# Gate weights one block later, a low part ahead of the third scan, value loads on SyncE

## The chip, the cores and the metric

The kernel runs on all 8 cores of one Trainium2 chip, each with its own program data and no exchange between them. The time is that of the slowest core, in device microseconds (us). Engines: TensorE (PE in the profile), VectorE (DVE), ScalarE (ACT), GpSimd (POOL) and SyncE (SP), which here only issues DMAs. They run independently and meet through counting semaphores.

## What is computed

One decoder layer over 1024 tokens of width 1024. The reference, cut to the part that the change touches:

```python
h = _rmsnorm(x, g_mix[l])
u = h @ w_in[l]
q, k, v, og, gk_lr, xr, xg = jnp.split(u, offsets, axis=-1)
glog = jax.nn.log_sigmoid(gk_lr @ w_gk[l] + b_gk[l]) / GLA_GATE_NORMALIZER   # gk_lr: 16 columns
o = _gla(qh, kh, vh, gh)                        # gated linear attention, 4 heads
xc = _causal_dwconv(xr, conv_lru_w[l], conv_lru_b[l])
hr = _rglru(xc, ...)                            # a = exp(-8 r softplus(-lam)), linear recurrence
x = x + concat(y_gla, hr * gelu(xg)) @ w_mix_out[l]
# then cross-attention over 256 memory tokens, and a gated feed-forward with a convolution
```

## The kernel before

**Tiling.** Each core computes 128 output tokens. For the two recurrences it works through the whole window of 1024 tokens that ends with its own. Channels lie on partitions; the contraction over 1024 input channels runs in KT = 8 blocks of 128. Weights come as 512 KB slots (128 x 1024 float32) from one stream; SyncE issues their loads in the order of the list `ORDER`, each when its buffer is free. `raw_own` has five such buffers; `raw_h` (four, laid over the upper blocks of the activations), `raw_early` and `raw_gla` become free later.

**Split products.** Where precision matters a matrix product is made of three: high part times high part, high times low, low times high. A *high part* is a rounding copy (`w_hi`, `a_hi`, by ScalarE or GpSimd), a *low part* is the difference raw - high (`w_lo`, `a_lo`, by VectorE or GpSimd). `w_hi` and `w_lo` are rings of five slots.

**The start** (blocks 0 to 7 of x, L663-696, L1155-1177, L1447-1473). The slots ("xr", 0) and ("xr", 1) are multiplied block by block as x arrives. ScalarE rounds block k to `a_hi` and squares it, VectorE makes `a_lo` and sums the squares into `acc`. The first 256 columns of the two slots are split by GpSimd (L524-532). The rank-16 gate codes are two groups of 16 matmuls (`gk_parts`, L652): the first after block 4, which needs `gkw`, the gate weights scaled by VectorE (L1467), the second after block 7.

**The middle.** TensorE's order is written out by hand: big projections over the window (`big`, L620) of xr 2, xr 3, `k0` and `k1`, between them small ones for the own tokens (`own`), the recurrence's gates (`gates(t, half)`, L635) and the log-gate logits. `k1` runs its blocks in the order 4, 5, 6, 7, 0, 1, 2, 3; `s_upper` is raised after the fourth of them, and from then on raw_h may be overwritten. Ahead of its first block stands `gates(3, 1)`, the last half of the fourth recurrence's gates, which needs the banks that ScalarE empties by four sigmoids (L1204). It also starts behind `ready` of `k1`, so behind its low part. VectorE's order around it: `recurrence(2)` (L1541: a product `ix`, the wait for ScalarE's root, products, a scan at L1557), then `rest_weights("k", 1)` (the low part of `k1`, L1434), the evacuation of `k0` into `kk` (L1514), the low parts of xk 0 to 3, and `recurrence(3)`. Then come the log gates (L1599), their scans into `kd` (L1606) and `bsum` (L1610), the evacuation of `k1` (L1614), the low part of xk 4, products, and the keys `xk` (L1620).

**TensorE after `k1`.** keys(0), keys(1) (24 matmuls each, L586), four `own_values` from raw_h (L596, L798), keys(2) to keys(4), transposes of `kd` (L833), keys(5), products with token-major x (`xt`, L812), level scores, the GLA output (L901-903). keys(2) waits for the evacuation of `k1`, keys(4) for the first key of VectorE, keys(5) for the low part of xk 5 and the second key. When the GLA output is done SyncE may fill `raw_gla` and what stands behind it; GpSimd splits four of those slots, for the values of the cross-attention at L961.

**ScalarE's order at that point** (L1229-1280): sigmoids of `gates(3, 0)`, Abs of the logits, sigmoids of `gates(3, 1)`, Tanh and Exp, Exp of the log gates (L1257), the issue of the four value loads behind a wait for `s_upper` (L1258-1260), the root of the fourth recurrence (L1217), the memory's roots, Ln (L1269).

Of the kernel before, what the change touches and what calls it, by code (L numbers as in the profile page):

```python
# [31 lines left out]
KT = D // P  # L32
# [78 lines left out]
X_LOADED = {k: 32 if k == 4 else 16 for k in range(1, KT)}  # L111
# [83 lines left out]
def build(nc, xT, xtok, xown, memT, wstream, params, w_gk_in, w_gk, w_gates, gain_rows, marks_in, y):  # L195
    ctx = ExitStack()
    with ctx:
# [235 lines left out]
        def _(sp):  # L433
# [37 lines left out]
            for k in range(1, KT):  # L471
                if k == 2:
                    for n in range(2):
                        second(n)
                elif k == 4:
                    for n in range(2):
                        remaining(n)
                    sp.dma_start(gkw[:, :, :], w_gk_in).then_inc(s_x[4], 16)
# [7 lines left out]
            for n in range(3, N_SLOTS):  # L486
                if ORDER[n][0] != "v":
# [17 lines left out]
        def _(pool):  # L505
# [18 lines left out]
            def split(n, cs, hi_done, lo_done, hi_count):  # L524
                pool.tensor_scalar(w_hi[:, n, cs], raw(n)[:, cs], 1.0, 1.0, ALU.mult, ALU.mult).then_inc(hi_done, 1)
                pool.wait_ge(hi_done, hi_count)
                pool.tensor_tensor(w_lo[:, n, cs], raw(n)[:, cs], w_hi[:, n, cs].bitcast(F32),
                                   ALU.subtract).then_inc(lo_done, 1)

            for n in range(2):  # L530
                pool.wait_ge(s_first[n], 16)
                split(n, slice(0, FIRST_COLS), s_fsh, s_fs, n + 1)
# [40 lines left out]
        def _(pe):  # L573
# [89 lines left out]
            for k in range(KT):  # L663
# [24 lines left out]
                if k == GK_GROUPS:  # L688
# [61 lines left out]
            big(("k", 1), {4: (lambda: gates(3, 1),), 7: (mem_squares,)}, (4, 5, 6, 7, 0, 1, 2, 3))  # L750
# [375 lines left out]
        def _(act):  # L1126
# [28 lines left out]
            for k in range(KT):  # L1155
                if k == 0:
                    for b in range(2):
                        hs = slice(b * HALF, (b + 1) * HALF)
                        act.wait_ge(s_x0[b], 16)
                        act.activation(a_hi[:, 0, hs], x[:, 0, hs], ACT.Identity, scale=col("g_mix")).then_inc(s_hhi, 1)  # L1160
                else:
# [96 lines left out]
            act.wait_ge(s_upper, 1)  # L1258
            for n in (SLOT["v", h] for h in range(GLA_HEADS)):
                act.dma_start(raw(n)[:, :], wstream[W_ROW[n], :, :]).then_inc(s_raw[RAW_OF[n][0]], 16)  # L1260

# [165 lines left out]
        def _(dve):  # L1427
# [19 lines left out]
            for k in range(KT):  # L1447
                for b, hs in enumerate((slice(0, HALF), slice(HALF, S)) if k == 0 else (slice(0, S),)):
                    dve.wait_ge(s_hhi, b + 1 if k == 0 else k + 2)
                    dve.scalar_tensor_tensor(a_lo[:, k, hs], x[:, k, hs], col("g_mix", k), a_hi[:, k, hs].bitcast(F32),  # L1450
                                             ALU.mult, ALU.subtract).then_inc(s_h, 1)
                if k == 1:
# [5 lines left out]
                elif k == 3:  # L1458
                    cs = slice(SECOND_COLS, D)
                    dve.wait_ge(s_fs, 2)  # L1460
# [4 lines left out]
                elif k == 4:  # L1465
                    dve.wait_ge(s_x[4], 32)
# [74 lines left out]
            def recurrence(t):  # L1541
# [3 lines left out]
                step(dve.tensor_tensor(b["ix"][:, :], b["ix"][:, :], b["xc"][:, :], ALU.mult))  # L1545
# [392 lines left out]
```

## Time and profile before

| | us |
|---|---|
| Median of 3 runs | 375.27 (374.92 to 376.07) |
| The profiled execution | 376.69 |
| Its slowest span (core 0) | 375.0 |
| Spans of the eight cores | 370.4 to 375.0 |

| Engine, core 0 | busy us | share |
|---|---|---|
| TensorE, matmuls | 364.7 | 97% |
| TensorE, weight loads | 314.5 | 84% |
| VectorE | 247.9 | 66% |
| ScalarE | 210.6 | 56% |
| GpSimd | 90.2 | 24% |

The span runs from a core's first to its last instruction. A row of the timeline has start, duration, engine, line, operation, output<-inputs and count; instructions of a kind that follow each other are merged. Matmuls are pipelined, so a pair's duration is longer than the distance to the next pair. Idle time in brackets names what ended it.

### The profile page before, as it was taken

The page shows a single profiled execution, that of the slowest core. Times are in us where ns is not written, and L with a number is a line of the kernel's source. Part 1 is how long each engine was busy: PE and PEld are TensorE (multiplying, and loading weights), DVE is VectorE, ACT ScalarE, POOL GpSimd, SP SyncE. Part 2 cuts the span into 40 slices and gives each one's busy share as a digit, 9 for nine tenths or more (in the row PEclk, how much of TensorE's full clock was granted, in tenths as well). Part 3 has the DMA queues.
Part 4 walks back from the last instruction along what each step waited for, and adds up shares of the span by engine and source line. Part 5 has one row for each costly group of instructions (what it writes and reads, how often), then busy time and mean ns, then how long its engine had stood idle before and what let it go on. Part 6 is the DMA issues. An engine that isn't in the chain of part 4 may idle for free.

```text
span 375.0 us, 6260 instructions; the slowest of 8 cores (370.4 to 375.0 us)
## 1 busy us (share of the span) xinstructions
PE 364.7 (97%) x2424; PEld 314.5 (84%) x2424; DVE 247.9 (66%) x422; ACT 210.6 (56%) x343; POOL 90.2 (24%) x73
## 2 busy tenths in 40 slices
PE   8999999999889999999999999999999999999993
PEld 8767867776658999999899798899898888889982
DVE  2799796999983999614153112334579888887584
ACT  3894749798988639503113120424458676666554
POOL 3079000003000000680008595791420000000000
PEclk9999999999989999999999999999999999999999
DMA  7992732416069014941199999908999999999401
GB/s 204 331 315 78 253 113 63 162 56 170 0 169 296 40 58 128 288 149 58 38 291 325 343 342 336 291 14 244 293 322 322 317 331 333 336 330 310 163 0 56
DMA packets 22476, 77.50 MB, mean 207 GB/s; under 512 B 2672, under 2 KB 3504, under 8 KB 22320
## 3 DMA queue, kind: packets, MB, share of 16 engines
q1 hardware_dynamic: 21296, 73.70, 61.5%
q10 hardware_dynamic: 1152, 3.41, 2.8%
q8 instruction: 19, 0.31, 0.4%
q14 instruction: 9, 0.07, 0.1%
HBM read 76.58 MB, written 0.52 MB: 206 GB/s over the span
## 4 chain that ended last, share of the span: by engine, by line
PE 71%; DVE 13%; DMA 6%; POOL 4%; ACT 2%; issue 2%; SPq 1%; DVEq 0%; POOLq 0%
PE ps L596 22%; PE ps L1062 8%; PE ps L606 6%; PE ps L1099 6%; PE ps L812 6%; PE ps L586 5%; PE ps L961 4%; DMA raw_h<-wstream 3%; PE ps L684 3%; POOL w_lo L521 3%; DVE w_lo L1434 2%; DMA x<-xT 2%; DVE lru_xc L1534 2%; PE ps L645 1%; DVE lru_ix L1557 1%
## 5 line engine op out<-in xcount | busy, mean ns | idle before, releaser
L516 POOL TENSOR_SCALAR w_hi<-raw_own 128x1024 fp32r<-128x1024 f32 x12 | 13.5, 1127 | 110.3 <-DVE lru_ix L1557 49.6
L1434 DVE TENSOR_TENSOR w_lo<-raw_own,w_hi 128x1024 fp32r<-128x1024 f32 x27 | 33.3, 1249 | 0.7 <-ACT w_hi L1141 0.7
L1141 ACT ACTIVATE w_hi<-raw_own 128x1024 fp32r<-128x1024 f32 x23 | 23.9, 1053 | 4.4 <-DMA raw_own<-wstream 2.3
L596 PEld LDWEIGHTS ps<-ht,raw_early 128*128 128x128 f32 x208 | 24.6, 190 | 0.6
L596 PE MATMUL ps<-ht,raw_early 128*128 128x130 f32 x208 | 24.9, 274 | 0.0
L606 PE MATMUL ps<-a_hi,w_hi 128*128 128x512 f32 x64 | 21.6, 419 | 0.0
L596 PEld LDWEIGHTS ps<-h_own,raw_own 128*128 128x128 f32 x160 | 18.5, 190 | 2.1 <-issue 2.0
L606 PE MATMUL ps<-a_lo,w_hi 128*128 128x512 f32 x64 | 20.1, 397 | 0.0
L606 PE MATMUL ps<-a_hi,w_lo 128*128 128x512 f32 x64 | 19.8, 390 | 0.0
L1062 PE MATMUL ps<-w_hi,ht_hi 128*128 128x512 f32 (+1 forms) x48 | 19.5, 407 | 0.0
L1339 ACT ACTIVATE ht<-x,par 128x130 f32<-128x130 f32 x16 | 6.5, 404 | 23.1 <-DVE x L1755 23.1
L521 POOL TENSOR_TENSOR w_lo<-raw_own,w_hi 128x1024 fp32r<-128x1024 f32 x8 | 19.1, 2388 | 0.7
L596 PE MATMUL ps<-h_own,raw_own 128*128 128x130 f32 x160 | 19.0, 276 | 0.0
L586 PE MATMUL ps<-m_hi,w_hi 128*128 128x256 f32 x64 | 18.5, 290 | 0.0
L1062 PE MATMUL ps<-w_hi,ht_lo 128*128 128x512 f32 (+1 forms) x48 | 18.1, 378 | 0.0
L586 PE MATMUL ps<-m_lo,w_hi 128*128 128x256 f32 x64 | 18.1, 283 | 0.0
L586 PE MATMUL ps<-m_hi,w_lo 128*128 128x256 f32 x64 | 18.1, 283 | 0.0
L1062 PE MATMUL ps<-w_lo,ht_hi 128*128 128x512 f32 (+1 forms) x48 | 17.9, 373 | 0.0
L606 PEld LDWEIGHTS ps<-a_hi,w_hi 128*128 128x128 f32 x64 | 11.5, 192 | 7.6 <-issue 5.8
L596 PEld LDWEIGHTS ps<-ht,raw_own 128*128 128x128 f32 x144 | 17.2, 190 | 0.6
L516 POOL TENSOR_SCALAR w_hi<-raw_h 128x1024 fp32r<-128x1024 f32 x7 | 7.3, 1048 | 42.6 <-DMA raw_h<-wstream 29.8
L1450 DVE SCALAR_TENSOR_TENSOR a_lo<-x,par,a_hi 128x1024 fp32r<-128x1024 f32 (+1 forms) x9 | 10.9, 1215 | 9.7 <-ACT a_hi L1160 5.4
(294 smaller groups left out, 1037.4 us busy)
## 6 DMA issues: line engine op xcount, KB each, us to landing
raw_own<-wstream SPq DMA_DIRECT2D x52, 512.0 KB, 7.2
raw_early<-wstream SPq DMA_DIRECT2D x28, 512.0 KB, 8.3
raw_h<-wstream SPq DMA_DIRECT2D x26, 512.0 KB, 9.1
raw_gla<-wstream SPq DMA_DIRECT2D x14, 512.0 KB, 9.7
x<-xT SPq DMA_DIRECT2D x7, 512.0 KB, 10.4
raw_own<-xtok SPq DMA_DIRECT2D x7, 512.0 KB, 4.7
raw_h<-wstream ACTq DMA_DIRECT2D x4, 512.0 KB, 7.7
mem_raw<-memT SPq DMA_DIRECT2D x1, 1024.0 KB, 4.8
```

The source lines that it names most:

```text
L516: pool.tensor_scalar(w_hi[:, i % SPLIT, :], raw(n)[:, :], 1.0, 1.0, ALU.mult, ALU.mult).then_inc(s_hi["pool"], 1)
L521: pool.tensor_tensor(w_lo[:, SPLIT_AT[n] % SPLIT, :], raw(n)[:, :], w_hi[:, SPLIT_AT[n] % SPLIT, :].bitcast(F32), ALU.subtract).then_inc(s ...
L586: mm = pe.matmul(out, w[:, SPLIT_AT[n] % SPLIT, ws], h[:, k, cols], start=first and m == 0, stop=last and m == 2)
L596: mm = pe.matmul(out, w[:, k * P:(k + 1) * P], rhs(k), start=(i == 0), stop=(i == KT - 1))
L606: mm = pe.matmul(out[:, b, :], w[:, SPLIT_AT[n] % SPLIT, ws], h[:, k, b * HALF:(b + 1) * HALF], start=(i == 0 and m == 0), stop=(i == KT - ...
L684: mm = pe.matmul(main[n][:, b, :], w[:, n, ws], h[:, k, b * HALF:(b + 1) * HALF], start=(k == 0 and m == 0), stop=(k == KT - 1 and m == 2))
L812: mm = pe.matmul(out, w[:, SPLIT_AT[n] % SPLIT, k * P:(k + 1) * P], kt[:, c, :], start=(c == 0 and k % 2 == 0 and m == 0), stop=(c == PRE ...
L961: mm = pe.matmul(ps[:, 2 * (1 - half) + mt, :], m[:, 2 * part + k, mt * P:(mt + 1) * P], w[:, SPLIT_AT[n] % SPLIT, k * HALF:(k + 1) * HALF ...
L1062: mm = pe.matmul(ps[:, UP_BANK + g % 2, 0:width], h[:, k, :], w[:, SPLIT_AT[n] % SPLIT, r * width:(r + 1) * width], start=(k == 0 and p == ...
L1099: mm = pe.matmul(ps[:, OUT_BANK + b, :], f[t % 4][:, :], w[:, SPLIT_AT[n] % SPLIT, b * HALF:(b + 1) * HALF], start=(t == 0 and p == 0), st ...
L1141: act.activation(w_hi[:, i % SPLIT, :], raw(n)[:, :], ACT.Identity).then_inc(s_hi["act"], 1)
L1434: dve.tensor_tensor(w_lo[:, i % SPLIT, :], raw(n)[:, :], w_hi[:, i % SPLIT, :].bitcast(F32), ALU.subtract).then_inc(s_lo["dve"], 1)
```

## The change

1. The load of `gkw` stands ahead of block 5 of x instead of block 4; VectorE's scaling and the first group of gate-code matmuls go one block back with it.
2. The first 256 columns of the two first slots are split by ScalarE (high) and VectorE (low), between the two halves of block 0 of x, instead of by GpSimd.
3. The low part of `k1` is made inside `recurrence(2)`, after its first product, and `gates(3, 1)` runs behind block 4 of `k1` instead of ahead of it.
4. The four value loads are issued by SyncE, ahead of the first token-major x, behind the same wait for `s_upper`, instead of by ScalarE.
5. The evacuation of `k1` stands directly behind `recurrence(3)`, ahead of the log gates, instead of behind their scans.

```diff
@@ -108,7 +108,7 @@
...
     [("xr", 0), ("xr", 1), ("xr", 2), ("xr", 3), ("k", 0), ("k", 1)])}
 
-X_LOADED = {k: 32 if k == 4 else 16 for k in range(1, KT)}
+X_LOADED = {k: 32 if k == 5 else 16 for k in range(1, KT)}
 
 PARAMS = {}
...
@@ -475,7 +475,8 @@
...
                     for n in range(2):
                         remaining(n)
-                    sp.dma_start(gkw[:, :, :], w_gk_in).then_inc(s_x[4], 16)
+                elif k == 5:
+                    sp.dma_start(gkw[:, :, :], w_gk_in).then_inc(s_x[5], 16)
                 sp.dma_start(x[:, k, :], xT[k, :, :]).then_inc(s_x[k], 16)
             slot(2)
...
@@ -484,6 +485,11 @@
...
                 sp.dma_start(wgk[row:row + GLA_LOWRANK, :], w_gk).then_inc(s_wgk, 16)
             for n in range(3, N_SLOTS):
+                if n == SLOT["xt", 0]:
+
+                    sp.wait_ge(s_upper, 1)
+                    for v in (SLOT["v", h] for h in range(GLA_HEADS)):
+                        sp.dma_start(raw(v)[:, :], wstream[W_ROW[v], :, :]).then_inc(s_raw[RAW_OF[v][0]], 16)
                 if ORDER[n][0] != "v":
                     slot(n)
...
@@ -521,15 +527,6 @@
...
                                    w_hi[:, SPLIT_AT[n] % SPLIT, :].bitcast(F32), ALU.subtract).then_inc(s_lo["pool"], 1)
 
-            def split(n, cs, hi_done, lo_done, hi_count):
-                pool.tensor_scalar(w_hi[:, n, cs], raw(n)[:, cs], 1.0, 1.0, ALU.mult, ALU.mult).then_inc(hi_done, 1)
-                pool.wait_ge(hi_done, hi_count)
-                pool.tensor_tensor(w_lo[:, n, cs], raw(n)[:, cs], w_hi[:, n, cs].bitcast(F32),
-                                   ALU.subtract).then_inc(lo_done, 1)
-
-            for n in range(2):
-                pool.wait_ge(s_first[n], 16)
-                split(n, slice(0, FIRST_COLS), s_fsh, s_fs, n + 1)
             pool.wait_ge(s_h, 6)
             pool.memset(ident[:, :], 0.0).then_inc(s_cst, 1)
...
@@ -685,7 +682,7 @@
...
                         if k == KT - 1:
                             mm.then_inc(s_big, 1)
-                if k == GK_GROUPS:
+                if k == GK_GROUPS + 1:
                     for j in range(1, GK_GROUPS):
                         pe.wait_ge(s_x[j], X_LOADED[j])
...
@@ -747,7 +744,7 @@
...
 
             big(("k", 0), {1: (lambda: gate_logits(1),), 5: (lambda: gates(3, 0),)})
-            big(("k", 1), {4: (lambda: gates(3, 1),), 7: (mem_squares,)}, (4, 5, 6, 7, 0, 1, 2, 3))
+            big(("k", 1), {5: (lambda: gates(3, 1),), 7: (mem_squares,)}, (4, 5, 6, 7, 0, 1, 2, 3))
 
             def keys(i):
...
@@ -1158,6 +1155,11 @@
...
                         act.wait_ge(s_x0[b], 16)
                         act.activation(a_hi[:, 0, hs], x[:, 0, hs], ACT.Identity, scale=col("g_mix")).then_inc(s_hhi, 1)
+                        if b == 0:
+                            for n in range(2):
+                                act.wait_ge(s_first[n], 16)
+                                act.activation(w_hi[:, n, 0:FIRST_COLS], raw(n)[:, 0:FIRST_COLS],
+                                               ACT.Identity).then_inc(s_fsh, 1)
                 else:
                     act.wait_ge(s_x[k], X_LOADED[k])
...
@@ -1255,10 +1257,6 @@
...
             step.settle()
             step(act.activation(gk_a[:, :, :], gk_a[:, :, :], ACT.Exp, scale=-1.0))
-            act.wait_ge(s_upper, 1)
-            for n in (SLOT["v", h] for h in range(GLA_HEADS)):
-                act.dma_start(raw(n)[:, :], wstream[W_ROW[n], :, :]).then_inc(s_raw[RAW_OF[n][0]], 16)
-
             step.settle()
             lru_roots(3)
...
@@ -1449,6 +1447,12 @@
...
                     dve.scalar_tensor_tensor(a_lo[:, k, hs], x[:, k, hs], col("g_mix", k), a_hi[:, k, hs].bitcast(F32),
                                              ALU.mult, ALU.subtract).then_inc(s_h, 1)
+                    if k == 0 and b == 0:
+                        cs = slice(0, FIRST_COLS)
+                        for n in range(2):
+                            dve.wait_ge(s_fsh, n + 1)
+                            dve.tensor_tensor(w_lo[:, n, cs], raw(n)[:, cs], w_hi[:, n, cs].bitcast(F32),
+                                              ALU.subtract).then_inc(s_fs, 1)
                 if k == 1:
                     cs = slice(FIRST_COLS, SECOND_COLS)
...
@@ -1457,13 +1461,12 @@
...
                 elif k == 3:
                     cs = slice(SECOND_COLS, D)
-                    dve.wait_ge(s_fs, 2)
                     for n in range(2):
                         dve.wait_ge(s_hi["act"], HI_COUNT[n])
                         dve.tensor_tensor(w_lo[:, n, cs], raw(n)[:, cs], w_hi[:, n, cs].bitcast(F32),
                                           ALU.subtract).then_inc(s_lo["dve"], 1)
-                elif k == 4:
-                    dve.wait_ge(s_x[4], 32)
+                elif k == 5:
+                    dve.wait_ge(s_x[5], 32)
                     dve.tensor_tensor(gkw[:, :, :], gkw[:, :, :],
                                       par[:, PARAMS["g_mix"]:PARAMS["g_mix"] + KT].unsqueeze(2)
...
@@ -1538,11 +1541,13 @@
...
                         ins.then_inc(s_xc, 1)
 
-            def recurrence(t):
+            def recurrence(t, inside=None):
                 b = lru[t % 2]
                 dve.wait_ge(s_sig, 8 * t + 8)
                 dve.wait_ge(s_xc, t + 1)
                 step(dve.tensor_tensor(b["ix"][:, :], b["ix"][:, :], b["xc"][:, :], ALU.mult))
+                if inside:
+                    inside()
                 dve.wait_ge(s_rec, t + 1)
                 step(dve.scalar_tensor_tensor(b["ts"][:, :], b["ra"][:, :], 1.0, b["ts"][:, :],
...
@@ -1584,13 +1589,13 @@
...
             for j in range(2):
                 evacuate_own(("q", j), qq[:, j, :], DK ** -0.5)
-            recurrence(2)
-            rest_weights("k", 1)
+            recurrence(2, lambda: rest_weights("k", 1))
             dve.wait_ge(s_scan, 3)
             evacuate(kk[:, 0, :], ("k", 0))
...
                 rest_weights("xk", i)
             recurrence(3)
+            evacuate(kk[:, 1, :], ("k", 1))
 
             flat_kd = kd[:, :, :, :].rearrange("p j c i -> p j (c i)")
...
@@ -1611,7 +1616,6 @@
...
                     step(ins)
             ins.then_inc(s_ex_in, 1)
-            evacuate(kk[:, 1, :], ("k", 1))
             rest_weights("xk", 4)
 
...
```

## Rows read from the trace of the kernel before

**Rows 1.** Cores: span and mean granted clock of three of the eight
```profile
core 0: 375.0 us, clock 0.994
...
core 2: 372.9 us, clock 0.998
...
core 4: 373.1 us, clock 0.998
```

**Rows 2.** Timeline, core 0, end of `k0` (start, duration, engine, line; brackets: idle before, releaser)
```profile
101.52 0.61 PE L606 MATMUL ps<-a_hi,w_lo 128*128 128x512 f32 x2
104.47 2.01 PE L645 MATMUL ps<-lru_xc,bd 64*128 64x512 f32 x4 [2.33 <-DVE w_lo L1434]
...
102.30 1.05 POOL L516 TENSOR_SCALAR w_hi<-raw_own 128x1024 fp32r<-128x1024 f32 x1 [10.53 <-PE ps L606]
...
102.34 2.08 DVE L1434 TENSOR_TENSOR w_lo<-raw_own,w_hi 128x1024 fp32r<-128x1024 f32 x1
```

**Rows 3.** Windows, core 0 (us, PE, PEld, DVE, ACT, POOL busy, PEclk, DMA share, GB/s)
```profile
102.00:107.00 5.00, 2.67 (x6) 0.94 (x6) 5.00 (x5) 3.32 (x4) 1.05 (x1) 0.76 0.26 81
```

**Rows 4.** Timeline, core 2, the same stretch
```profile
101.58 0.61 PE L606 MATMUL ps<-a_lo,w_hi 128*128 128x512 f32 x2
102.03 0.61 PE L606 MATMUL ps<-a_hi,w_lo 128*128 128x512 f32 x2
103.91 1.13 PE L645 MATMUL ps<-lru_xc,bd 64*128 64x512 f32 x4 [1.27 <-DVE w_lo L1434]
...
98.13 1.05 ACT L1141 ACTIVATE w_hi<-raw_own 128x1024 fp32r<-128x1024 f32 x1
...
102.12 1.39 ACT L1204 ACTIVATE lru_ix<-ps,par 64x512 f32<-64x512 f32 x2
103.54 1.91 ACT L1253 ACTIVATE gk_a<-gk_b 128x2048 f32<-128x2048 f32 x1
...
102.66 1.20 DVE L1434 TENSOR_TENSOR w_lo<-raw_own,w_hi 128x1024 fp32r<-128x1024 f32 x1
```

**Rows 5.** Timeline, value loads on ScalarE's queue and what follows: core 2, then core 0
```profile
111.84 2.05 ACTq L1260 DMA_DIRECT2D raw_h<-wstream  x4
113.97 1.28 ACT L1217 ACT_TABLE_LOAD   x1 [0.22 <-ACT gk_a L1257]
...
116.51 1.28 ACT L1217 ACT_TABLE_LOAD   x1 [1.58 <-issue]
```

**Rows 6.** Timeline, core 2, SyncE's queue and VectorE and TensorE after the third window
```profile
107.29 2.60 SPq L454 DMA_DIRECT2D raw_own<-xtok  x3
...
116.36 1.23 DVE L1547 SCALAR_TENSOR_TENSOR lru_ts<-lru_ra,lru_ts 128x1024 f32<-128x1024 f32 x1 [5.69 <-ACT lru_ts L1217]
...
128.23 1.20 DVE L1514 TENSOR_TENSOR kk<-ps,rstd 128x1024 f32<-128x1024 f32 x1
...
137.96 2.35 DVE L1434 TENSOR_TENSOR w_lo<-raw_own,w_hi 128x1024 fp32r<-128x1024 f32 x2
...
129.73 0.36 PE L586 MATMUL ps<-m_hi,w_hi 128*128 128x256 f32 x1
...
139.89 0.36 PE L586 MATMUL ps<-m_hi,w_hi 128*128 128x256 f32 x1
```

**Rows 7.** Timeline, the start: core 4, then core 2
```profile
24.28 1.92 PE L658 MATMUL ps<-x,gkw 128*32 128x512 f32 x16
...
19.75 1.28 DVE L1450 SCALAR_TENSOR_TENSOR a_lo<-x,par,a_hi 128x1024 fp32r<-128x1024 f32 x1 [0.17 <-ACT a_hi L1163]
...
21.46 0.30 PEld L684 LDWEIGHTS ps<-a_lo,w_hi 128*128 128x128 f32 x2 [0.46 <-DVE a_lo L1450]
...
22.79 1.31 DVE L1450 SCALAR_TENSOR_TENSOR a_lo<-x,par,a_hi 128x1024 fp32r<-128x1024 f32 x1
```

**Rows 8.** Chain that ended last, core 2, 175 to 212 us (start, duration, what)
```profile
182.66 12.64 DMA raw_h<-wstream
...
209.41 2.60 PE ps L961 x10
```

## The prediction

> **What bounds the kernel now.** I read the page first, then the cores, then the waits of TensorE, then timelines around each wait. By the page's busy times (in the section on the profile) TensorE works for 97% of the span: what an edit is worth is what TensorE stops waiting for on the core that ends last. The profiled execution took 376.69 us, 1.69 more than its slowest span. The median of the runs shown is 375.27, so a typical slowest span is about 373.6. Core 0 ends last at 375.0, cores 4 and 2 follow at 373.1 and 372.9 [rows 1]. The reader should see that three places hold the waits.
>
> First, the end of `k0`. A pair of matmuls takes 0.45 us (102.03 - 101.58), so core 2's TensorE is through at 102.48 and starts the gates at 103.91: 1.43 us lost to the low part of `k1`, which VectorE makes only after the third scan [rows 4]. On core 0 the gap is 104.47 - 101.97 = 2.50 us: GpSimd's rounding began 0.04 us ahead of VectorE's subtraction, and that took 2.08 us where core 2's took 1.20 [rows 2, 4]. The granted clock of 102 to 107 us is then 0.76, between the levels 1.2 and 2.4 GHz, and the gates take 2.01 us against 1.13 [rows 2 to 4].
>
> The Trainium skill (SBUF — State Buffer, section "SBUF: two separate sides") says that a VectorE operation with two SBUF inputs and a GpSimd operation that reads SBUF lock each other out for a whole instruction, whoever starts first. By that rule, which the trace supports, the same kernel can lose the extra microsecond on another core in another execution; were it a property of core 0 alone, the sum below would be the same in its profile, and the median's gain less sure.
>
> Second, the start. Core 2's TensorE waits for `a_lo` at 21.46, at the end of a chain of x transfers, ScalarE and VectorE that the change leaves. Core 4 was later than that chain: `a_lo` of block 4 was done at 21.03 and its matmuls need about 2.1 more, 23.1, yet the gate-code matmuls begin at 24.28 [rows 7].
>
> Third, core 2's values for the cross-attention: raw_h takes 12.64 us to land after the GLA output, then GpSimd splits four slots, and TensorE resumes at 209.41 [rows 8]. It moves with TensorE.
>
> **The change, part by part.**
>
> *Low part of `k1` ahead, gates one block later.* VectorE can start when ScalarE's rounding ends, 98.13 + 1.05 = 99.18, and is done near 100.4; TensorE wants it at 102.48: 2.1 us spare. TensorE then runs block 4 of `k1` (three pairs, 1.36 us) and starts the gates at 103.84; ScalarE has emptied their banks by 102.12 + 1.39 = 103.51, 0.33 spare [rows 4]. The gap of 1.43 goes. Behind VectorE's wait for ScalarE stand the third recurrence, `kk` of `k0` and the four xk low parts, about 1.3 us later; VectorE idles 5.69 us ahead of the fourth root [rows 6], which covers it. GpSimd's one rounding of about 102.8 may now meet a recurrence product or the scan; at most about 0.9 us (2.08 - 1.20), under the same cover.
>
> But the gates start at the same moment as before (103.84 against 103.91), and ScalarE's Abs runs until about 105.4 anyway [rows 4]. So ScalarE's chain of sigmoids, exponentials and root does not move with TensorE, and VectorE's chain behind it neither. **What is late next** is that chain. The tightest meeting is keys(5): its low part, the first of the two that begin at 137.96, is done at 137.96 + 1.13 + 0.04 = 139.13 (1.13 is the spacing within the pair, less than half of 2.35), and TensorE wanted it at 139.89: 0.76 spare [rows 6].
>
> *Value loads to SyncE.* The four issues occupy ScalarE's queue for 2.05 us from 111.84, mostly under its own Exp; the idle time behind is 0.22 us on core 2, 1.58 on core 0, where the upper half was read later [rows 5]. So the chain gains 0.22 on core 2. On SyncE the loads wait for the fourth block of `k1`, near 110.0, and the three xtok loads issued from 107.29 on [rows 6] queue behind them, some 5 us later. Of these the first is rounded behind the exponentials that follow the scans, and those ended just ahead of 128.23 [rows 6]: over 10 us of cover. The values are read at about 121 (after 102.48 come eight blocks of 1.36, the gates of 1.13, memory sums and 48 matmuls of keys at some 0.12), 11 us after issue. I cost both at nothing; without that cover they would cost what they land late.
>
> The Trainium skill (DMA: Bandwidth & Descriptors, section "Issuing engines are not separate DMA queues") says that another issuing engine only saves sequencer time. By that rule the move is worth the 0.22 or 1.58 us of those rows and no bandwidth, as I take it.
>
> *Evacuation of `k1` ahead of the log gates.* TensorE read it at 129.73, just after 128.23 + 1.16 = 129.4 [rows 6]. With TensorE 1.4 us early, that would have become the wait. Moved, it is out of the way; the log-gate scans come 1.1 us later, the sum up to the old place is unchanged, so keys(5) is not touched. ScalarE's exponentials of `kd` start 1.1 us later, ahead of products that stand behind 2.2 us of other VectorE work.
>
> So core 2 gains the smaller of 1.43 and 0.76 + 0.22 = 0.98: **0.98 us**.
>
> *First weight parts off GpSimd.* ScalarE and VectorE idle at the start, and on core 4 up to 24.28 - 23.1 = 1.2 us come back; on core 2 nothing. No row here shows ScalarE rounding 256 columns between the two halves of x; I bound it by -0.4 us (the second half pushed back by one such instruction's time) and +1.2, and take 1.0 on core 4.
>
> *Gate codes one block later.* The load and the same matmuls move behind block 5; On core 2 the low pairs of block 4 start at 21.46; four pairs end the block, two more come before block 5's low pairs, so TensorE wants the next `a_lo` at 21.46 + 6 x 0.45 = 24.2, and had it at 22.79 + 1.31 = 24.1 even with the scaling of the gate weights ahead of it, which is now behind [rows 7]. I take zero; the other bound is 0.4 lost, should VectorE come that much later after its two added low parts.
>
> **The sum.** Core 2: 372.9 - 0.98 = 371.9. Core 4: 373.1 - 1.0 - 1.0 = 371.1. Core 0 ended `k0` 0.51 us ahead of core 2 and loses its two extra delays, so it follows core 2: about 371.4. Slowest 371.9, plus 1.69: 373.6 against 376.69 in the profile. The gain there is 3.1 us, mostly core 0's. The runs' median of 375.27 holds less of that: the quickest, 374.92, is a span of 373.2, as cores 2 and 4 have, and less 1.0 it gives 373.9. Between 373.6 and 373.9 I take **373.7 us**, 0.4% faster.
>
> **The rivals.**
>
> *Only VectorE's bound remains* (same). If the median before was set by a core such as core 2 and not by core 0's lockout, the change brings 0.98 or only the 0.76 of the meeting: 375.27 - 0.9 = 374.4. For it: cores 2 and 4 are close. Against: 375.27 lies above what they give.
>
> *The whole gap comes back.* If the meetings are looser than read, core 2 gains 1.43 and core 4 2.4: 371.5 + 1.69 = 373.2. Against: the 0.76 is a plain difference of two rows.
>
> *The bursts collide* (slower). After the GLA output every core asks for weights at once; core 0 came some 1.5 us behind the others and now comes with them. If raw_h then lands later than 12.64 us on the core that ends last, all of it goes through GpSimd's chain to the end [rows 8]. It decides from 1.0 us of extra landing (nothing gained) and from 2.1 us makes the kernel slower by 1.1; at 2.5 the time is 375.27 - 1.0 + 2.5 = 376.8. Against: the other seven are in step already.
>
> *The early part loses*: a late gate code or ScalarE's wait for the second slot's first part holds back a_hi. Worth 0.4 us at most: 374.1.
>
> **How the numbers follow.** About 0.3% (1.1 us) is what a measurement here can tell from no change. The forecast with its neighbours down to 372.7 has 0.50, the whole gap 0.08, the early loss at 374.1 0.05 (just faster); VectorE's bound alone 0.30; the collision 0.07. Faster 0.63, same 0.30, slower 0.07. The range, 372.7 to 375.2, takes in both bounds of the early part and most of the same case; the collision and what lies below are left out.
>
> **What would show it.** The wait of the fourth gates' first half for w_lo gone; clock 1.00 on core 0 in 102 to 107; gates still near 103.9 on core 2; a new wait of TensorE, about 0.4 us, at keys(4) or keys(5) for VectorE; no wait for `kk` or raw_h at 121; 0 us idle between ScalarE's Exp and its table load; core 4's codes near 23.1. The prediction is wrong if a wait for a sigmoid appears at the moved gates, if TensorE waits for `a_lo` of block 5, or if raw_h lands over a microsecond later.

## The result, and the profile after

The changed kernel is **0.46% faster**: the ratio of its runs to those of the kernel before is 0.9954, 95% interval 0.9938 to 0.997. On the median of 375.27 us that is 373.5 us; 373.7 was predicted. In some executions the cores of one or both dies ran at a lower clock (a span of 390 us or more): the ratio is of executions without them, and below, the start excepted, such cores are left out and the others, called undisturbed, are used.

The profiled execution took 375.31 us, where that of before took 376.69. The view of the cores, after, six of the eight (against [rows 1]):

```profile
core 0: 371.1 us, clock 0.998
...
core 2: 368.7 us, clock 0.996
core 3: 372.8 us, clock 0.992
core 4: 369.2 us, clock 0.996
...
core 7: 373.3 us, clock 0.998
```

Core 0 gained 3.9 us, core 2 4.2, core 4 3.9, and yet the slowest span fell only from 375.0 to 373.3: two cores that are not named in [rows 1], 3 and 7, now end last. The change did not do that, nor, on cores 2 and 4, most of the 4 us (below). The waits of TensorE on core 2 (who waited, for whom, total, times, longest):

```profile
PE ps L647 <- POOL eps L513: 1.1, 1, 1.1
PE ps L681 <- DVE w_lo L1454: 0.8, 1, 0.8
PE ps L1096 <- ACT f_hi L1406: 0.3, 1, 0.3
PE ps L583 <- DVE xk L1624: 0.3, 1, 0.3
```

The wait of `gates(3, 1)` for the low part is gone; the last row is new, and stands on every core. The timeline of core 2's TensorE, VectorE and GpSimd at the end of `k0`, against [rows 4]:

```profile
101.78 0.61 PE L603 MATMUL ps<-a_hi,w_lo 128*128 128x512 f32 x2
102.33 1.13 PE L642 MATMUL ps<-lru_xc,bd 64*128 64x512 f32 x4
103.39 0.72 PE L603 MATMUL ps<-a_hi,w_hi 128*128 128x512 f32 x2
...
97.58 1.23 DVE L1432 TENSOR_TENSOR w_lo<-raw_own,w_hi 128x1024 fp32r<-128x1024 f32 x1 [1.54 <-ACT w_hi L1138]
...
101.52 3.02 DVE L1562 TENSOR_TENSOR_SCAN lru_ix<-lru_ra,lru_ts 128x1024 f32<-128x1024 f32 x1
...
101.20 1.20 POOL L522 TENSOR_SCALAR w_hi<-raw_own 128x1024 fp32r<-128x1024 f32 x1 [10.79 <-PE ps L603]
```

The gap of 1.43 us ahead of the gates is 0.10 (102.33 - 101.78 - 0.45). GpSimd's rounding now begins 0.32 us ahead of VectorE's scan, and the scan takes 3.02 us where it took 2.29. Then the new wait, in the timeline of TensorE and VectorE:

```profile
132.51 0.28 PE L583 MATMUL ps<-m_hi,w_lo 128*128 128x256 f32 x1
133.07 0.36 PE L583 MATMUL ps<-m_hi,w_hi 128*128 128x256 f32 x1 [0.28 <-DVE xk L1624]
...
132.50 0.75 DVE L1624 TENSOR_TENSOR xk<-ps,m_rstd 128x256 f32<-128x256 f32 x2
...
136.18 2.35 DVE L1432 TENSOR_TENSOR w_lo<-raw_own,w_hi 128x1024 fp32r<-128x1024 f32 x2
```

The first matmul of keys(4) comes 0.56 us behind its forerunner where the others come 0.12: 0.44 us are lost there, and another 0.07 behind it, as the next one starts only at 133.26, 0.19 us later.

**How the experiments are read.** Two points of each core's timeline cut the span in three. The *start* ends where the first column sum of squares begins (L700 before, L697 after). The *middle* runs from there to the first matmul of the GLA output with `qq` and `state`. The *rest* took 192.7 to 194.5 us in the two profiles, and its mean over eight cores was much the same (193.35 and 193.12). Start and middle of the eight cores, in us:

| | start ends at | middle |
|---|---|---|
| before | 34.5 to 36.4 | 142.71 to 142.88 on six cores, 143.21 on core 3, 145.67 on core 0 |
| after | 34.0 to 38.1 | 141.96 to 142.03 on all |

The mean start was 35.55 us in both profiles. Cut this way, the gains of the three cores of the forecast are these, in us:

| | start | middle | rest | together |
|---|---|---|---|---|
| core 0 | -0.48 | 3.70 | 0.68 | 3.90 |
| core 2 | 1.63 | 0.80 | 1.84 | 4.27 |
| core 4 | 1.85 | 0.90 | 1.11 | 3.86 |

Only the middle is steady from execution to execution. On core 2 block 2 of x was rounded from 11.41 us on, where it was 13.06 before: the 1.63 us of its start are an earlier landing. Core 7, which ends last, was late at the start (37.06) and in the rest (194.18). Core 3 was late at the start alone (38.05), and there not only by a late landing. After a gap of 2.78 us ahead of the first product its granted clock fell, which core 7's did not after 2.40. The windows of 11 to 16 us (columns as in [rows 3]), core 3, then core 7:

```profile
11.00:16.00 5.00, 5.00 (x16) 3.90 (x15) 4.17 (x7) 4.57 (x7) 0.00 (x0) 0.66 1.02 369
11.00:16.00 5.00, 5.00 (x22) 3.91 (x23) 3.90 (x6) 4.61 (x7) 0.00 (x0) 1.00 1.02 363
```

For the time, the mean span of all undisturbed cores of a kernel's executions is compared with that of the kernel before on the same chip; behind the sign stands one standard error, reckoned as if the cores were independent.

### The profile page after: what moved, and what is told of

Its sections match the earlier page's. It is cut to its first block, busy times and chain, and to the rows that moved or that the text cites. A ratio compares the mean times of both kernels' runs of the same rounds, so it can differ in the third digit from the quotient of the medians.

```text
span 373.3 us, 6259 instructions; the slowest of 8 cores (368.7 to 373.3 us)
## 1 busy us (share of the span) xinstructions
PE 363.1 (97%) x2424; PEld 314.5 (84%) x2424; DVE 248.4 (67%) x424; ACT 211.6 (57%) x345; POOL 87.8 (24%) x69
## 3 DMA queue, kind: packets, MB, share of 16 engines
q10 hardware_dynamic: 576, 1.31, 1.0%
## 4 chain that ended last, share of the span: by engine, by line
PE 72%; ACT 8%; DVE 8%; DMA 6%; POOL 4%; issue 2%; SPq 0%; DVEq 0%; POOLq 0%; ACTq 0%
PE ps L593 22%; PE ps L1059 8%; PE ps L603 6%; PE ps L681 6%; PE ps L1096 6%; PE ps L809 6%; PE ps L958 4%; DMA raw_h<-wstream 3%; POOL w_lo L527 3%; PE ps L583 2%; DMA raw_own<-wstream 2%; PE ps L642 2%; DVE w_lo L1432 2%; ACT lru_ix L1206 1%; POOL w_hi L522 1%
## 5 line engine op out<-in xcount | busy, mean ns | idle before, releaser
L1432 DVE TENSOR_TENSOR w_lo<-raw_own,w_hi 128x1024 fp32r<-128x1024 f32 x27 | 32.5, 1220 | 2.3 <-ACT w_hi L1138 2.2
L593 PE MATMUL ps<-ht,raw_own 128*128 128x130 f32 x144 | 17.2, 274 | 0.0
```

Source lines behind the costliest of these rows:

```text
L593: mm = pe.matmul(out, w[:, k * P:(k + 1) * P], rhs(k), start=(i == 0), stop=(i == KT - 1))
L1432: dve.tensor_tensor(w_lo[:, i % SPLIT, :], raw(n)[:, :], w_hi[:, i % SPLIT, :].bitcast(F32), ALU.subtract).then_inc(s_lo["dve"], 1)
```

## Experiments

**1. The low part alone.** Kernel before, with

```diff
-            recurrence(2)
-            rest_weights("k", 1)
+            recurrence(2, lambda: rest_weights("k", 1))
...
-            big(("k", 1), {4: (lambda: gates(3, 1),), 7: (mem_squares,)}, (4, 5, 6, 7, 0, 1, 2, 3))
+            big(("k", 1), {5: (lambda: gates(3, 1),), 7: (mem_squares,)}, (4, 5, 6, 7, 0, 1, 2, 3))
```

> Kernel before with only the low part of k1 ahead of the third scan and the fourth gates' second half one block later. All theories read the stretch from the first column sum of squares (ones,acc) to the first GLA output matmul (qq,state): 142.71 to 142.88 us on six cores of the kernel before, 143.2 on core 3, 145.7 on core 0, and 141.97 on every core of the changed kernel. Theory A (VectorE's meetings bound the rest): the wait for w_lo (1.3 us) goes on all cores, but kk of k1 is still evacuated behind the log-gate scans, about 60.6 us + 32.7 after that column sum, and TensorE now asks for it 1.3 us earlier, so a wait of about 1.0 us for kk stands ahead of the third key; the stretch is about 142.4 us, only 0.4 shorter, and the same on all cores. Rival B (kk's place is irrelevant): 141.97 us already here. In the time of the slowest core: ratio to before about 0.998 by A on quiet cores, down to 0.993 if core 0's additional 2.9 us was a usual part of the median.

Measured: middle 142.62, 142.74, 143.17 and 143.21 us on the four undisturbed cores; mean span 372.32 ± 0.35 against 372.70 ± 0.25. The gates came 68.3 us behind the column sum, as before. In the waits of TensorE, core 1:

```profile
PE ps L586 <- DVE kk L1514: 1.0, 1, 1.0
```

Theory A had the wait right on core 1 (it is 1.5 us on core 0) and the gain too large: on a core that did not have core 0's delay, the low part alone brings nothing that can be told, because the evacuation of `k1` takes it.

**2. The same, with `k1` evacuated ahead of the log gates.**

```diff
             recurrence(3)
+            evacuate(kk[:, 1, :], ("k", 1))
...
-            evacuate(kk[:, 1, :], ("k", 1))
             rest_weights("xk", 4)
```

> The first experiment's kernel with kk of k1 evacuated ahead of the log gates as well; value loads still by ScalarE, start untouched. Theory A: the wait for kk is gone, the new wait is the one of the fifth key's matmuls for the first key (about 0.3 to 0.6 us), the same stretch from column sum to GLA output is 142.0 to 142.2 us; it is longer than the changed kernel's 141.97 by at most the 0.22 us that ScalarE idles behind the value loads. Rival B: no difference to the first experiment. Rival C (the value loads on ScalarE matter much more than 0.22): 142.5 or more. Ratio to before about 0.997 to 0.998.

Measured: middle 142.21, 142.24, 142.40 and 142.92 us; mean span 372.09 ± 0.29. The wait for `kk` is gone, the wait for the first key is 0.5 us on core 1 and 1.2 on core 0. On core 0 ScalarE idled 1.01 us behind its issue of the value loads:

```profile
111.31 2.84 ACTq L1260 DMA_DIRECT2D raw_h<-wstream  x4
114.23 1.28 ACT L1217 ACT_TABLE_LOAD   x1 [1.01 <-issue]
```

A's 142.0 to 142.2 is met by two cores within 0.04 us, C's 142.5 or more by one, and the fourth lies between. But one cause covers all four: ScalarE idled 0.34, 0.30, 0.46 and 1.01 us there, and each middle is 141.97 us plus what this exceeds the 0.08 us of the changed kernel by, to within 0.05.

**3. The value loads back on ScalarE**, all else as in the changed kernel:

```diff
-                if n == SLOT["xt", 0]:
-                    sp.wait_ge(s_upper, 1)
...
+            act.wait_ge(s_upper, 1)
+            for n in (SLOT["v", h] for h in range(GLA_HEADS)):
+                act.dma_start(raw(n)[:, :], wstream[W_ROW[n], :, :]).then_inc(s_raw[RAW_OF[n][0]], 16)
```

> The changed kernel with only the four value loads back on ScalarE's queue. Read: idle time of ScalarE ahead of the table load that follows the Exp of the log gates (0 in the changed kernel, 0.22 to 1.58 us before), and the stretch from column sum to GLA output (141.97 us). As predicted: 0.2 us idle on most cores, and the stretch longer by the same 0.2, because the wait of the fifth key is at the end of ScalarE's and VectorE's chain; up to 1.6 where the upper half is read late. Rival: VectorE absorbs it and the stretch stays 141.97. Ratio to before 0.001 above the changed kernel's 0.9954 at most on quiet cores.

Measured: middle 142.29, 142.36, 142.37, 142.39, 142.73 and 142.85 us on six cores, so 0.3 to 0.9 us above 141.97; mean span 371.22 ± 0.14, where the kernel of experiment 5, whose middle is 141.97, has 370.64 ± 0.15 on the same chip. ScalarE on core 1, whose middle is 142.85:

```profile
112.22 1.92 ACT L1254 ACTIVATE gk_a<-gk_a 128x2048 f32<-128x2048 f32 x1
112.23 2.77 ACTq L1257 DMA_DIRECT2D raw_h<-wstream  x4
115.08 1.28 ACT L1214 ACT_TABLE_LOAD   x1 [0.95 <-ACT gk_a L1254]
```

The four issues took 2.77 us there, 2.29 on core 0, against 2.05 on core 2 of [rows 5]. What they exceed the Exp of 1.92 by stands in the path, in full: idle 0.95 and 0.47, middle longer by 0.88 and 0.40; on all six cores, as on the four of experiment 2, the middle is longer by the idle time less 0.08 us, to within 0.05. On SyncE they start at 108.72 in the changed kernel (core 2) and TensorE waits for no value. The issues are not steadily shorter there (1.74 to 3.24 us over the undisturbed cores of the versions that issue them on SyncE), but no work stands behind them.

**4. What stretched core 0.** Kernel before, with one copy ahead of the low part of `k1`, so that GpSimd begins first:

```diff
             recurrence(2)
+            dve.wait_ge(s_hi[hi_by(SLOT["k", 1])], HI_COUNT[SLOT["k", 1]])
+            step(dve.tensor_copy(w_lo[:, SPLIT_AT[SLOT["k", 1]] % SPLIT, 0:256], raw(SLOT["k", 1])[:, 0:256]))
+            step.settle()
             rest_weights("k", 1)
```

> Kernel before with one copy of 256 columns (some 0.3 us with its settling) on VectorE ahead of the low part of k1, so that GpSimd's rounding, which began 0.05 to 0.22 us behind that subtraction on most cores, begins ahead of it on nearly all. Theory L (whoever begins first keeps the other out: in three executions the subtraction took 2.05 to 2.08 us on the three cores where GpSimd began 0.04 to 0.06 us ahead, and 1.20 us on the seventeen where it began behind): the subtraction takes 1.9 to 2.1 us on nearly all undisturbed cores, the fourth gates' second half comes 69.2 to 69.4 us behind the column sum instead of 68.3, the granted clock of the five us behind falls on these cores as it did on core 0, and the stretch to the GLA output is near 145.5 us; time some 0.3% above before, as before's slowest core is often such a core already. Rival (the long subtraction was an accident of those cores or of low clock): 0.3 us later only, subtraction 1.2 us, stretch 143.0.

Measured: the subtraction took 1.94 to 2.04 us on seven of eight cores; on the eighth, core 1, GpSimd began ahead of the copy itself, which then took 1.11 us instead of 0.27. The gates came 69.33 to 69.68 us behind the column sum. Mean span 374.70 ± 0.29 against 372.73 ± 0.22; 64% of the cores were at 374 us or above, 23% before. VectorE and GpSimd on core 2:

```profile
101.69 0.27 DVE L1589 CAST w_lo<-raw_own 128x256 fp32r<-128x256 f32 x1
101.99 1.94 DVE L1434 TENSOR_TENSOR w_lo<-raw_own,w_hi 128x1024 fp32r<-128x1024 f32 x1
...
101.79 1.07 POOL L516 TENSOR_SCALAR w_hi<-raw_own 128x1024 fp32r<-128x1024 f32 x1 [8.03 <-PE ps L606]
```

Theory L stands. The middle, though, was 143.84 to 144.19 us on three cores and 145.47 to 146.66 on five: on the three the granted clock stayed at 1.00, on the others it fell, as on core 0 of [rows 3]; the gap ahead of the gates, 2.35 to 2.66 us on the three and 2.33 to 2.41 on the five, does not by itself say which.

**5 to 8. What bounds the rest: the meetings with VectorE.** The changed kernel, with the reciprocals and keys 0 and 1 of VectorE moved ahead of the two `kd` products (the diff leaves out the same lines where they stood):

```diff
             rest_weights("xk", 4)
...
+            dve.wait_ge(s_mstd, 2)
+            dve.reciprocal(m_rstd[:, :], m_rstd[:, :]).then_inc(s_mrec, 1)
+            dve.reciprocal(m_rec[:, :], m_rec[:, :]).then_inc(s_mrec, 1)
+            dve.wait_ge(s_mrec, 2)
+            for i in range(2):
+                key(i)
             dve.wait_ge(s_evac, EVACUATED["k", 1])
```

> The changed kernel with the two reciprocals and the first two keys of the cross-attention ahead of VectorE's two kd products. Theory A (VectorE's meetings): the wait of TensorE for the first key (0.44 us between the two matmuls around it) goes, but the low part of the sixth key's weights, spare by only about 0.1 us, becomes the next wait of about 0.35 us; the stretch from column sum to GLA output falls from 141.97 by only 0.1 us to about 141.9. Rival: there is no second meeting and the whole 0.44 comes: 141.5.

Measured: middle 141.96 to 141.99 us on eight cores. The transposes came 0.51 us earlier, and all of it was lost behind them. TensorE at keys(5), then VectorE's low part that it waited for, on core 2:

```profile
139.17 0.39 PE L583 MATMUL ps<-m_hi,w_hi 128*128 128x256 f32 x1 [0.26 <-DVE w_lo L1432]
...
137.90 2.35 DVE L1432 TENSOR_TENSOR w_lo<-raw_own,w_hi 128x1024 fp32r<-128x1024 f32 x2
```

Then also the low part of xk 5 ahead of keys 2 and 3:

```diff
+            rest_weights("xk", 5)
             for i in range(2, 4):
                 key(i)
-            rest_weights("xk", 5)
```

> As the kernel with the reciprocals ahead, and the low part of the sixth key's weights ahead of the third and fourth keys as well. Theory A: no wait for VectorE is left between 103 and 140 us, the stretch from column sum to GLA output is 141.5 us (141.97 - 0.44), ratio to before 0.001 below the changed kernel's. Rival: a later meeting (the next weights' low parts, the transposed keys) takes it and the stretch stays at 141.9.

Measured: 141.83 and 141.84 us on the two undisturbed cores, so 0.14 of the 0.51, and the rest is the rival: TensorE met the low parts of `kd` next (gaps of 0.18 and 0.10 us). Then `qk` and keys 4 and 5 behind these, and xt 1 rounded behind the high parts of `kd`:

```diff
-            dve.wait_ge(s_kq, 2)
-            dve.tensor_tensor(qk[:, :, :], own_q, own_k, ALU.mult).then_inc(s_qk, 1)
-            key(4)
             for c in range(PRE):
...
+            dve.wait_ge(s_kq, 2)
+            dve.tensor_tensor(qk[:, :, :], own_q, own_k, ALU.mult).then_inc(s_qk, 1)
+            key(4)
             key(5)
```

> As the kernel with the reciprocals and the sixth key's low part ahead, which left two small gaps of TensorE at the transposed products (0.18 and 0.10 us), where it met VectorE's low parts of kd. Now the queries' product with the keys and the fifth key stand behind these low parts on VectorE, and ScalarE rounds xtok 1 behind the high parts of kd. Theory A (what is left of the 0.44 is this meeting): the stretch from column sum to GLA output is 141.5 us on undisturbed cores, against 141.97 in the changed kernel and 141.83 without this edit. Rival: another meeting behind it (the low part of xtok 1, lev) takes it: 141.8 or more. Ratio to before 0.001 below that of the changed kernel, less than the times can tell.

Measured: 142.21 to 142.26 us on eight cores, worse than without it: the rival again. TensorE's waits on core 1, between 100 and 182 us:

```profile
PE ps L809 <- DVE xk L1624: 0.5, 1, 0.5
```

The products with xt 0 reuse the banks of keys 4 and 5 from their middle on, and that I had overlooked. Last, each key behind one pair of low parts:

```diff
             for c in range(PRE):
...
+                if c in (1, 3):
+                    key(4 + c // 2)
...
-            key(4)
-            key(5)
```

> The kernel that put the fifth and sixth keys behind all low parts of kd made TensorE wait for the fifth key's evacuation (0.50 us, in the middle of the first block of products with xtok, whose later halves reuse the keys' banks), and its stretch was 142.23 us. Here the fifth key stands behind the first pair of low parts and the sixth behind the second pair, the queries' product with the keys behind them all. Theory A: by the difference of rows each is then ready over 1 us ahead of its use, no wait of TensorE for VectorE is left from 103 to 150 us, and the stretch from column sum to GLA output is 141.97 - 0.44 = 141.5 us on undisturbed cores, 1.3 below the kernel before. Rival (the rows ahead of the change are all looser than this and another meeting comes): 141.8 or more. Ratio to before about 0.994, by 0.001 below the changed kernel.

Measured: 141.45, 141.46, 141.47 and 141.47 us on the four undisturbed cores, and no wait of TensorE of 0.2 us or more between 100 and 182 us on core 1. VectorE there:

```profile
138.92 0.88 DVE L1659 SCALAR_TENSOR_TENSOR kd_lo<-ps,srec,kd_hi 128x256 fp32r<-128x256 f32 x2
139.70 0.42 DVE L1624 TENSOR_TENSOR xk<-ps,m_rstd 128x256 f32<-128x256 f32 x1
140.03 0.87 DVE L1659 SCALAR_TENSOR_TENSOR kd_lo<-ps,srec,kd_hi 128x256 fp32r<-128x256 f32 x2
140.81 0.42 DVE L1624 TENSOR_TENSOR xk<-ps,m_rstd 128x256 f32<-128x256 f32 x1
```

The whole 0.44 us came back, and with it the 0.07 of the restart behind the wait. Mean span 370.56 ± 0.28, 1.70 below before on its chip; the changed kernel was 1.70 below on its own (371.03 ± 0.26 against 372.73 ± 0.22). So the half microsecond is shown in the middle, and is too small for the times: that this version beats the changed kernel as a whole is not shown by them.

**9 to 11. The start.** Kernel before with the first parts split on ScalarE and VectorE (the diff of that part alone):

> Kernel before with only the split of the first 256 columns of slots 0 and 1 on ScalarE and VectorE. Read: time from TensorE's first projection matmul to the column sum: 26.8 to 27.8 us on the cores before, 26.0 to 28.6 after. Theory S (GpSimd's serial chain of four instructions of about 0.7 us held the second slot): the waits of 0.7 to 1.8 us for GpSimd's w_lo ahead of the first two slots disappear on all eight cores; the column sum is some 0.7 us earlier on cores where both parts landed before 8 us, and no earlier where they land late. Rival T (landing alone decides): waits for w_lo of the same total, now by VectorE, and the column sum no earlier. Rival U (the change delays the landing: parts landed at 9.5 and 10.0 us on two cores of the changed kernel, at 7.9 us at the latest in the kernel before): late landings appear here as well, and ratio to before 1.000 or above. By S the ratio is 0.997 to 0.999.

Kernel before with the gate weights and codes one block later alone:

> Kernel before with only the gate weights loaded and used one block of x later. As predicted: nothing, ratio 1.000 within its interval, the column sum within 0.3 us of before on cores whose parts landed alike. Theory V (the 128 KB ahead of block 4 hold back the low part for which TensorE waited at 21.46 on core 2): the short wait for a_lo in block 4 goes and the column sum is 0.2 to 0.5 us earlier, ratio 0.9985. Rival W (late landings of the first parts come from this edit): first parts land later than 8 us on some cores.

The changed kernel with the first parts on GpSimd again:

> The changed kernel with the first 256 columns of slots 0 and 1 split on GpSimd again, all else as changed. Theory S: waits for GpSimd's low parts of 0.7 to 1.8 us return ahead of the first slots on all cores, the column sum is 0.7 to 1 us later than in the changed kernel on cores with like landings; ratio to before 0.002 above the changed kernel's. Rival U (the split on ScalarE delays landings or a_hi and costs what it gains): ratio the same as the changed kernel's or lower, and no landing later than 8 us.

Measured: mean spans 372.16 ± 0.30 and 372.50 ± 0.35, both against 372.70 ± 0.25; and 371.27 ± 0.17 against 370.64 ± 0.15 of experiment 5's kernel, which has the same middle. The gate codes alone brought nothing that can be told, as predicted. The first parts alone brought 0.54 us in the mean span, which is not clear of its error of 0.39; taking them back from the changed kernel cost 0.63 ± 0.23. Theory S came out half: the waits for GpSimd's `w_lo` did not return on all cores (none of 0.2 us or more on four of eight), and waits for `w_lo` remain with the split on VectorE. Where there was something to gain, GpSimd and TensorE in the kernel before show, core 2:

```profile
7.57 0.73 POOL L527 TENSOR_TENSOR w_lo<-raw_own,w_hi 128x256 fp32r<-128x256 f32 x1
8.26 0.85 POOL L525 TENSOR_SCALAR w_hi<-raw_own 128x256 fp32r<-128x256 f32 x1
9.19 0.72 POOL L527 TENSOR_TENSOR w_lo<-raw_own,w_hi 128x256 fp32r<-128x256 f32 x1
...
9.97 0.50 PE L684 MATMUL ps<-a_hi,w_hi 128*128 128x512 f32 x1 [0.66 <-POOL w_lo L527]
```

**12. The changed kernel once more.**

> The changed kernel once more, for a comparison with the others on the same chip and for a further look at the start. If the late landings of the first weight parts (9.5 and 10.0 us on two cores) belong to the change, they are here again; if they are chance, all first parts land before 8.7 us, as in the other kernels with the same start, and the column sum is between 34 and 36.6 us on all cores. Stretch from column sum to GLA output 141.97 us.

Measured: first parts rounded from 5.7 to 7.5 us, none late; the column sum at 34.2 to 36.9, two cores later than I expected because block 2 of x landed there past 14.2 us; middle 141.98 to 142.03. Over all profiles, with every core counted, the start ended at 35.43 ± 0.11 us on the 64 cores with the new split and at 35.81 ± 0.13 on the 48 with GpSimd's; ScalarE or GpSimd began with the first part at 6.79 and 6.67 us in the mean. The product of the second slot began at 9.17 against 9.81 us, so 0.64 us earlier, but not all of it lasts. When ScalarE rounds block 2 of x decides how much:

| block 2 of x rounded from | start ended, new split | start ended, GpSimd's |
|---|---|---|
| below 12.5 us | 34.76 ± 0.11 (29 cores) | 35.15 ± 0.12 (20) |
| 12.5 to 13.3 | 35.57 ± 0.09 (18) | 35.72 ± 0.22 (10) |
| 13.3 and later | 36.43 ± 0.13 (17) | 36.59 ± 0.18 (18) |

Where x is late, the chain behind it takes what the first parts gave. On five of the 112 cores, two with the new split and three without, the clock fell in the start as on core 3 above; their starts, 37.0 to 38.5 us, hold the four latest of all. The late first part of core 7 of the profile after, ScalarE:

```profile
5.39 0.72 ACT L1157 ACTIVATE a_hi<-x,par 128x512 fp32r<-128x512 f32 x1 [2.16 <-DMA x<-xT]
10.01 0.42 ACT L1161 ACTIVATE w_hi<-raw_own 128x256 fp32r<-128x256 f32 x1 [3.90 <-DMA raw_own<-wstream]
```

A first part later than 8.7 us came on 2 of the 64 cores, both in that one execution: rival U falls, the change does not delay the landings as a rule. What decides which core's transfers come late stays open.

## Why the prediction was right, and where it was not

- **Low part and gates: right.** The wait is gone, no sigmoid takes its place, and the gates stand 68.32 us behind the column sum where they stood 68.27.
- **What is late next: right in kind.** The new wait of about 0.4 us was named, at keys(4) or keys(5), and came at keys(4), 0.44 us. The sum for core 2 said 0.98 and its middle gained 0.80 (142.77 - 141.97). TensorE reached keys(0) 1.31 us earlier behind the column sum, as 0.10 of the gap stayed, and the stop at keys(4) took 0.51 (0.44 and the 0.07 behind it). The term "the smaller of 1.43 and 0.76 + 0.22" took the meeting at keys(5) alone and left out that at keys(4), after which keys(5) has 0.1 us to spare, as the experiment with early reciprocals showed.
- **Evacuation of `k1`: right.** Left in place it is a wait of 1.0 to 1.5 us (experiment 1).
- **Value loads: mis-sized.** "The chain gains 0.22 on core 2" was the term, and it stood for the typical core; putting them back cost 0.3 to 0.9 us on six cores, and the idle time of 0.22 would by the same rows cost 0.14. The reason given, ScalarE's own queue, was right: experiments 2 and 3 have idle time and loss equal. What was missed is that the length of the issues varies from core to core, and that the meetings behind them decide whether it counts: before the change, idle times of 0.08 to 0.46 us stood beside middles of 142.70 to 142.88, without order. The steps by their means over typical cores: 142.84 before (seven cores), 142.94 with the low part (four), 142.44 with `kk` too (four), 141.97 with the loads moved. As the last step, on these few cores, the loads are half of the middle's gain. The sentence drawn from the Trainium skill (DMA: Bandwidth & Descriptors, section "Issuing engines are not separate DMA queues"), that another issuer saves only sequencer time, agrees with this.
- **Core 0: right, and shown.** Three cores of the twenty undisturbed ones with the late low part (profiles of before and of experiments 9 and 10) had GpSimd 0.04 to 0.06 us ahead and a subtraction of 2.05 to 2.08 us; on the other seventeen VectorE led and it took 1.20. On none of the cores with the early low part were the gates late. Which core has it changes from execution to execution (0, 5, 4). At 2.9 us on three cores of twenty it is worth 0.4 us in the mean span, and more in the slowest. The rule of the Trainium skill (SBUF — State Buffer, section "SBUF: two separate sides") is what these rows show, and so is the scan's 3.02 us; the cover named for it held. What the extra microsecond costs behind it is not fixed: on three of experiment 4's eight cores it came without the lower clock of core 0.
- **The start: the step that failed.** "On core 2 nothing" took the wait for `a_lo` at 21.46, behind one execution's landing of x, as the bound of a typical core. For an x as late as that (block 2 rounded from 13.06) the table of experiment 12 bears it out, as it shows little or nothing; where x lands early the new split is worth 0.39 ± 0.16 us. Over all cores it is 0.38 ± 0.17 in the start and, by the two versions of the changed kernel, 0.63 ± 0.23 in the mean span: likely, a little over two errors each. The wait of 0.66 us for GpSimd's second low part at 9.97, which the sum does not name, is where it most likely comes from. The 1.0 us for core 4 was 1.85, with a first part used at 5.16 us instead of 7.91, so mostly landing. A sign I gave, core 4's codes near 23.1, forgot that the codes move a block later; they came at 25.14.
- **The slowest core: not foreseen.** The sum gave 371.9, 371.1 and 371.4 us to cores 2, 4 and 0 and took the slowest of them. They took 368.7, 369.2 and 371.1, and the slowest was core 7 with 373.3, which the sum does not hold. The start moved by up to 4 us between cores, with the landing of the first weights and of x and the clock behind it, which is more than the change gives, and the sum kept these times as they were in one profile.
- **Rivals.** *Only VectorE's bound remains* (374.4, a ratio of 0.998) lies outside the interval. *The whole gap comes back* has a time inside it (373.2), but its mechanism is not there: 0.51 us of the gap is still paid at keys(4), and only experiment 8's version gets it. *The bursts collide*: the rest behind the GLA output is no longer. *The early part loses* (374.1, at the interval's edge): not in the mean; two cores of one profile lost a microsecond or more by late landings, which none of the other 62 cores with the edit had.

So 373.7 was near partly by luck, as the parts of the sum were off in both directions: the middle a little less than said, the start more, the value loads a larger share and the low part a smaller, and the slowest core another one.

## What to carry to other kernels

A gap removed from the busiest engine is worth the smallest spare of every meeting behind it, so list the meetings in order and compute the spare of each: here three lay within 0.5 us; removing the first alone gave nothing, two gave 0.14 us, all three 0.51. Two engines that reach one resource within 0.2 us of each other are a race that one profile shows on one core of eight; look at the same rows on all cores before calling a core an exception. An issue of DMAs on a computing engine costs what it exceeds its cover by, and its length varies from core to core.

## What the runs showed of the hardware

- A VectorE instruction that starts behind a GpSimd one took up to the length of that one on top, in each of three kinds: a copy of 256 columns 1.11 instead of 0.27 us, a subtraction of 1024 columns 2.08 instead of 1.20, a scan 3.02 instead of 2.29. The other way round GpSimd's rounding took 1.87 to 2.07 us instead of 1.04 to 1.25.
- Four issues of 512 KB took 1.81 to 3.53 us of ScalarE's queue over the undisturbed cores, and 1.74 to 3.24 of SyncE's (1.75 on core 2 of the changed kernel).
- After 18 gaps of TensorE of 1.95 to 2.78 us, in the start or ahead of the gates on undisturbed cores, the granted clock fell 13 times and stayed at 1.00 five times (2.14, 2.35, 2.40, 2.42 and 2.66 us).
